# Eight context tiles of the second block's first gate and up products, computed in the first block

### Which function is being tuned?

```python
# first block: l = 0
x = x + 0.5 * swiglu(rms_norm(x, ffn1_norm), ...)              # "f1"
h = rms_norm(x, mix_norm); proj = h @ w_in                     # "win"
x = x + concat([gdn_mixer(...), dilated_mixer(...)]) @ w_out   # convs, band attention, delta rule
x = x + 0.5 * swiglu(rms_norm(x, ffn2_norm), ...)              # "f2"
x = rms_norm(x, final_norm)

# second block: h = x (latent), hc = ctx (context), l = 0, 1
mod  = silu(c) @ w_ada[l] + b_ada[l]          # 9 x 1024 shifts, scales, gates
modc = silu(c_ctx) @ w_ada[l] + b_ada[l]
h  = h  + 0.5 * gt1  * (silu(u @ w1) * (u @ w3)) @ w2,  u  = ada_norm(h, g_ffn1, sh1, sc1)    # "f10"
hc = hc + 0.5 * cgt1 * (silu(uc @ w1) * (uc @ w3)) @ w2, uc = ada_norm(hc, g_ffn1, csh1, csc1)
...
```

### What does the change do?

Of the second block's first feed-forward, the context half of the gate and up products of tiles 14 to 21 is computed in the first block, when the weights of these tiles are fetched and split a second time. Tile 14 stands at the border between the first feed-forward and the mixer, tiles 15 to 19 are tasks at the end of the mixer's list, tile 20 goes with the delta rounds, tile 21 stands at the border ahead of the second feed-forward. For this the context's norm is computed at the end of the first feed-forward, into a buffer that lies over the modulation's vectors and row slots; so modulation rows 0 to 15 are made in the first feed-forward (12 before), the other 8 of the first block in the second one, and the vectors are loaded again. The eight products are held where the context input lies in X, copied by DMA to HB, and the input is loaded again. Later, tiles 14 to 21 run with 256 columns, and ScalarE and VectorE form the context half's high and low parts from HB.

```diff
-ADA = {"f1": 12, "f2": 12, "f10": 48, "f20": 48, "f11": 24, "f21": 0}
-
-ADAS = {"f1": 28, "f2": 25, "f10": 27, "f20": 27, "f11": 27, "f21": 28}
+ADA = {"f1": 16, "f2": 8, "f10": 48, "f20": 48, "f11": 24, "f21": 0}
+
+ADAS = {"f1": 25, "f2": 25, "f10": 27, "f20": 27, "f11": 27, "f21": 28}
+
+
+FIRST = 14
+
+ADA10 = [2] * (FIRST - 1) + [1, 0] * ((NF - FIRST) // 2) + [3, 3, 3, 3, 2, 2, 2]
...
-        self.last_ada, self.hold = None, ((0, 70), (0, 71))
+        self.last_ada, self.hold = None, ((0, 14), (0, 15), (0, 70), (0, 71))
...
+            if (l, b) in ((0, 15), (0, 23)):
+                self.add("derive", key=(0, 0), arg="gate" if b == 23 else "norm")
+            elif b % 24 == 23:
                 self.add("derive", key=(l, b // 24))
...
-        turns, share = 0, lambda i: min(i * ADA[p] // ADAS[p], ADA[p])
+    def ffn(self, p, n, begun, gate, old, stat=None, beside=None, aside=iter(())):
+
+        turns, share = 0, lambda i: sum(ADA10[:i]) if p == "f10" else min(i * ADA[p] // ADAS[p], ADA[p])
         junk = self.TM.take(5, 6)
         for j in range(NF):
-            g, u = (begun.get((p, x, j)) or self.gemm((p, x, j), [(p + x, k, 128 * j, 128) for k in range(8)], n)
-                    for x in "gu")
+            cols = 256 if p == "f10" and j >= FIRST else n
+            g, u = (begun.get((p, x, j)) or self.gemm((p, x, j), self.tile(p, x, j), cols) for x in "gu")
             t = self.TM.get()
-            self.add("ffn_h", key=(p, j), n=n, b=g, b2=u, t=t, need=old)
+            self.add("ffn_h", key=(p, j), n=cols, b=g, b2=u, t=t, need=old, arg=cols < n)
             self.PS.done(g, ("silu", (p, j)))
             self.PS.done(u, ("hm", (p, j)))
             self.TM.done(t, ("hl", (p, j)))
             if j:
                 self.ada(share(turns + 1) - share(turns), junk)
                 turns += 1
+            next(aside, None)
         self.add("exp_table")
...
+        roots = []
+        stat = self.ffn("f1", 256, dict(zip(keys, self.pair(keys, wts, 256, need))), None, (), aside=self.context(roots))
+        rc = roots[0]
+
+        stat, rb, wts = self.border(stat, FIRST, [("win", k, 128 * j, 128) for k in range(8) for j in range(2)])
         need = self.norm_to_u("mix_norm", rb, self.lastU)
-        rc, stat = self.mix1(wts, need)
-        wts = self.fetch(self.first_of("f2"))
-        rb = stat.rsqrt(D)
+        stat = self.mix1(wts, need)
+        stat, rb, wts = self.border(stat, NF - 1, self.first_of("f2"))
         need = self.norm_to_u("ffn2_norm", rb, self.lastU)
         keys = [("f2", "g", 0), ("f2", "u", 0)]
         begun = dict(zip(keys, self.pair(keys, wts, 256, need)))
         norm = ("n10", 0, 0, ("mm", ("f2", "u", NF - 1)), "U1")
         stat = Stat(self, "f2", 256, "sq2")
-        stat = self.ffn("f2", 256, begun, None, (("mm", ("wout", 7)),), stat, self.ada_half(*norm, 1, rc))
+        stat = self.ffn("f2", 256, begun, None, (("mm", ("wout", 7)),), stat, self.ada_half(*norm, 1, rc), self.restore())
...
+    def context(self, roots):
+
+        for _ in range(9):
+            yield
+        stat = Stat(self, "c0", 256)
+        for k in range(8):
+            stat.add_("XC", k, ("x2", 0))
+            yield
+        for _ in range(5):
+            yield
+        roots.append(stat.rsqrt(D, o=256))
+        for _ in range(6):
+            yield
+        half = self.ada_half("nc", 0, 0, ("ada", (0, 15)), "UC", 1, roots[0])
+        for some in (4, 4):
+            for _ in range(some):
+                next(half)
+            yield
+
+    def restore(self):
+
+        yield
+        self.add("rows", need=(("mm", ("fc", "u", NF - 1)),))
+        self.add("cs_load", need=(("mm", ("fc", "u", NF - 1)),))
+        self.add("cs", key=1)
+        self.add("hb", need=(("hm", ("fc", NF - 1)), ("mm", ("wout", 7))))
+        for _ in range(3):
+            yield
+        self.add("x_again", need=(("x2", "hb"),))
+
+    def fill(self, j):
+
+        need = tuple(("ul", ("nc", k, 1)) for k in range(8))
+        wts = [self.weights(self.tile("f10", x, j)) for x in "gu"]
+        b, b2 = self.PS.get(), self.PS.get()
+        self.gemm(("fc", "g", j), None, 256, x="UC", need=need, wts=wts[0], b=b)
+        yield
+        self.gemm(("fc", "u", j), None, 256, x="UC", need=need, wts=wts[1], b=b2)
+        t = self.TM.get()
+        self.add("fill_h", key=("fc", j), b=b, b2=b2, t=t)
+        self.PS.done(b, ("silu", ("fc", j)))
+        self.PS.done(b2, ("hm", ("fc", j)))
+        self.TM.done(t, ("hm", ("fc", j)))
+        yield
+
+    def border(self, stat, j, pieces):
+        work = self.fill(j)
+        next(work)
+        wts = self.fetch(pieces)
+        rb = stat.rsqrt(D)
+        next(work)
+        return stat, rb, wts
...
+        def fill(j):
+            yield from PS.room(2)
+            yield from TM.room()
+            work = self.fill(j)
+            next(work)
+            yield split + (("P", 2750),)
+            yield from TM.room()
+            next(work)
+            yield split + (("P", 2750), ("A", 2950), ("D", 420))
+
+        def filler(j):
+            for _ in range(20):
                 yield
-            for k in range(8):
-                stat.add_("XC", k, ("x2", 0))
-                yield
-            yield
-            yield
-            roots.append(stat.rsqrt(D, o=256))
+            yield from self.fill(j)
...
-        order = "c0 c1 q0 q4 v b0 b1 o0 c2 c3 q1 q5 b2 b3 o1 c4 c5 c6 c7 s0 s1 q2 q6 b4 b5 o2 u0 u1 u2 u3 k0 k1 q3 q7 b6 b7 o3 c8 c9 c10 c11 s2 d w0 w1 g0 g1"
-        kinds = dict(c=conv, g=gate, q=attn_qk, b=band, o=band_out, s=conv_silu, u=unit, k=lambda i: by_token(i, 4, "K"),
+        order = "c0 c1 q0 q4 v b0 b1 o0 c2 c3 q1 q5 b2 b3 o1 c4 c5 c6 c7 s0 s1 q2 q6 b4 b5 o2 u0 u1 u2 u3 k0 k1 q3 q7 b6 b7 o3 c8 c9 c10 c11 s2 d w0 w1 g0 g1 x15 x16 x17 x18 x19"
+        kinds = dict(c=conv, x=fill, g=gate, q=attn_qk, b=band, o=band_out, s=conv_silu, u=unit, k=lambda i: by_token(i, 4, "K"),
...
-        for _ in rounds([*[delta(o, d) for o in range(2) for d in range(2)], gates(), context()], 6):
+        for _ in rounds([*[delta(o, d) for o in range(2) for d in range(2)], gates(), filler(NF - 2)], 6):
...
+    HI, LO = {}, {}
+    with ExitStack() as st:
+        HI["UC"], LO["UC"] = sb("UCH", [128, 8, 256], F32R, st), sb("UCL", [128, 8, 256], F32R, st)
     CS, w_ada = sb("CS", [128, 2, 1024]), sb("w_ada", [128, 2, 1024])
...
+                if s.arg:
+                    w.wait_ge(*at("x2", "hb"))
+                    act.activation(HI[p][:, j, 256:512], HB[:, j - FIRST, :], ACT.Copy)
+                act.activation(HI[p][:, j, 0:s.n], TM(s.t, s.n), ACT.Copy).then_inc(*up("hh", s.key))
+            elif k == "fill_h":
+                w.wait_ge(*at("mm", ("fc", "g", s.key[1])))
+                w.each(s.t.after)
+                act.activation(TM(s.t, 256), PS(s.b, 256), ACT.Silu).then_inc(*up("silu", s.key))
...
+                if s.arg:
+                    w.wait_ge(*at("x2", "hb"))
+                    dve.tensor_tensor(LO[p][:, j, 256:512], HB[:, j - FIRST, :], HI[p][:, j, 256:512].bitcast(F32), ALU.subtract)
+                dve.tensor_tensor(LO[p][:, j, 0:s.n], h, HI[p][:, j, 0:s.n].bitcast(F32),
+                                  ALU.subtract).then_inc(*up("hl", s.key))
+            elif k == "fill_h":
+                w.wait_ge(*at("silu", s.key))
+                w.wait_ge(*at("mm", ("fc", "u", s.key[1])))
+                dve.tensor_tensor(X[:, s.key[1] - FIRST, 256:512], TM(s.t, 256), PS(s.b2, 256),
+                                  ALU.mult).then_inc(*up("hm", s.key))
...
+            elif s.kind == "cs_load":
+                w.each(s.need)
+                sp.dma_start(CS[:].rearrange("p v k -> p (v k)"),
+                             bass.AP(tensor=cvec.tensor, offset=0, ap=[[0, 128], [1, 2048]])).then_inc(*landed("cvec", 1))
+            elif s.kind == "hb":
+                w.each(s.need)
+                sp.dma_start(HB[:], X[:, :, 256:512]).then_inc(*landed("x2", "hb"))
+            elif s.kind == "x_again":
+                w.each(s.need)
+                sp.dma_start(X[:, :, 256:512], xs[:, :, 256:512]).then_inc(*landed("x2", 1))
```

More of the change, by code:

```diff
@@ L405, in begin_ffn, with tile @@
                           [self.first_of(p), [(p + "g", k, 128, 128) for k in range(8)]], order, need, first_st)
+    def tile(self, p, x, j):
+        return [(p + x, k, 128 * j, 128) for k in range(8)]
     def down(self, p, m):
         return [(p + "d", k, 128 * m, 128) for k in range(NF)]
-    def ffn(self, p, n, begun, gate, old, stat=None, beside=None):
-        turns, share = 0, lambda i: min(i * ADA[p] // ADAS[p], ADA[p])
+    def ffn(self, p, n, begun, gate, old, stat=None, beside=None, aside=iter(())):
+        turns, share = 0, lambda i: sum(ADA10[:i]) if p == "f10" else min(i * ADA[p] // ADAS[p], ADA[p])
         junk = self.TM.take(5, 6)
         for j in range(NF):
```

(82 more changed lines are left out.)

7 lines of the change are left out of this document (2 added, 5 removed).

### Where does the old version spend its time?

How to read it: one execution, slowest core, us unless ns; L and a number is a source line. 1 busy time by engine, 2 the same in 40 slices (tenths; PEclk the granted TensorE clock), 3 DMA queues, 4 the chain that set the end, 5 groups by cost and what they waited for, 6 DMA issues and landing times.

```text
span 2657.7 us, 38440 instructions
## 1 busy us (share of the span) xinstructions
PE 2567.2 (97%) x15728; PEld 2278.7 (86%) x15728; DVE 1668.7 (63%) x2629; ACT 1105.1 (42%) x1720; POOL 66.1 (2%) x60
## 2 busy tenths in 40 slices
PE   7998898999999999999999999999999999998998
PEld 7998798999888888778888888889888888888998
DVE  6767645777677665656644777655555446776655
ACT  5446654555322224444243422224222225655553
POOL 0001031000000000000000000000000000010000
PEclk9999999999999999999999999999999999999999
DMA  7775202675555543112222455553444423244554
GB/s 260 234 233 183 83 17 68 208 238 178 167 182 186 177 144 100 58 40 72 96 90 84 135 185 179 177 170 113 136 140 139 133 97 133 84 132 157 178 192 148
DMA packets 109536, 380.44 MB, mean 143 GB/s; under 512 B 11952, under 2 KB 15792, under 8 KB 108976
## 3 DMA queue, kind: packets, MB, share of 16 engines
q1 hardware_dynamic: 108352, 372.80, 42.6%
q10 hardware_dynamic: 1008, 5.18, 0.5%
HBM read 376.88 MB, written 1.05 MB: 142 GB/s over the span
## 4 chain that ended last, share of the span: by engine, by line
PE 89%; DVE 5%; ACT 3%; issue 2%; DMA 0%; SPq 0%; ACTq 0%; DVEq 0%
PE B L1497 26%; PE B L1498 25%; PE B L1499 25%; DVE w_lo L2126 2%; ACT w_hi L1819 1%; PE B L1758 1%; PE B L1741 1%; PE B L1512 1%; PE B L1651 1%; PE B L1513 1%; PE B L1664 1%; PE B L1514 1%; PE B L1748 1%; DVE AC L2371 1%; DVE TMP L2153 0%
## 5 line engine op out<-in xcount | busy, mean ns | idle before, releaser
L1497 PE MATMUL B<-U,w_hi 128*128 128x256 f32 (+1 forms) x2896 | 958.3, 331 | 7.7 <-DVE w_lo L2126 7.5
L1498 PE MATMUL B<-U,w_hi 128*128 128x256 f32 (+1 forms) x2896 | 950.1, 328 | 0.0
L1499 PE MATMUL B<-U,w_lo 128*128 128x256 f32 (+1 forms) x2896 | 950.0, 328 | 0.0
L2126 DVE TENSOR_TENSOR w_lo<-w_raw,w_hi 128x1024 fp32r<-128x1024 f32 (+3 forms) x583 | 683.6, 1185 | 391.9 <-ACT w_hi L1819 391.2
L1819 ACT ACTIVATE w_hi<-w_raw 128x1024 fp32r<-128x1024 f32 (+3 forms) x583 | 590.2, 1018 | 491.8 <-PE B L1499 470.4
L1497 PEld LDWEIGHTS B<-U,w_hi 128*128 128x128 f32 x2896 | 545.6, 188 | 64.3 <-issue 7.4
L1498 PEld LDWEIGHTS B<-U,w_hi 128*128 128x128 f32 x2896 | 545.5, 188 | 52.4 <-issue 1.5
L1499 PEld LDWEIGHTS B<-U,w_lo 128*128 128x128 f32 x2896 | 545.5, 188 | 51.9
L1497 PE MATMUL B<-HHf,w_hi 128*128 128x256 f32 (+1 forms) x1122 | 363.8, 324 | 1.7 <-DVE w_lo L2126 1.6
L1499 PE MATMUL B<-HHf,w_lo 128*128 128x256 f32 (+1 forms) x1122 | 362.9, 323 | 0.0
L1498 PE MATMUL B<-HLf,w_hi 128*128 128x256 f32 (+1 forms) x1122 | 362.9, 323 | 0.0
(11 more groups left out here) (355 smaller groups left out, 2537.9 us busy)
## 6 DMA issues: line engine op xcount, KB each, us to landing
w_raw<-in_w SPq DMA_DIRECT2D x504, 512.0 KB, 4.2
w_ada<-in_w SPq DMA_DIRECT2D x144, 512.0 KB, 3.3
w_raw<-in_w SPq DMA_DIRECT2D x58, 384.0 KB, 3.4
w_raw<-in_w SPq DMA_DIRECT2D x8, 320.0 KB, 2.8
X<-in_x SPq DMA_DIRECT2D x2, 1024.0 KB, 9.7
w_raw<-in_w SPq DMA_DIRECT2D x8, 256.0 KB, 2.7
BW<-in_bias ACTq DMA_DIRECT2D x1, 1536.0 KB, 10.3
K<-in_consts ACTq DMA_DIRECT2D x2, 640.0 KB, 4.5
```

The costliest lines, as they stand in the source:

```text
L1497: pe.matmul(o, hi, xh, start=i == 0 and s.start, stop=False)
L1498: pe.matmul(o, hi, xl, start=False, stop=False)
L1499: e = pe.matmul(o, lo, xh, start=False, stop=i == last and s.stop)
L2126: dve.tensor_tensor(w_lo[:, plan.slot[u], 0:n], w_raw[:, plan.ring[u], 0:n], w_hi[:, plan.slot[u], 0:n].bitcast(F32), ALU.subtract).then_i ...
```

### What were the times without the change?

| | |
|---|---|
| median of 3 runs | 2664.79 us (2658.33 to 2680.1) |
| profiled execution | 2659.51 us, span 2657.7 us |
| TensorE busy | 2567.2 us (97%), 15728 matmuls |
| VectorE busy | 1668.7 us (63%) |
| ScalarE busy | 1105.1 us (42%) |
| mean DMA rate | 143 GB/s |

### What did the forecast say?

The prediction took TensorE to bound the kernel. It summed 17 (mixer) + 10 (borders) + 3 (clock) + 2 (delta rounds) + 2 (mixer's clock) - 4 (losses) = 30 us gained, so 2634 us, range 2614 to 2657.

### Did it help?

| | before | after |
|---|---|---|
| median | 2659.24 us (2658.05 to 2680.1, 7 runs) | 2690.3 us (2682.75 to 2701.12, 7 runs) |
| ratio to before | | 1.01, 95% interval 1.0077 to 1.0124 |
| profiled execution, span | 2657.7 us | 2699.3 us |

The change costs 31 us in the medians; the ratio, which takes all runs, is 1.0%, some 27 us.

What follows compares the result with a forecast made beforehand.

Steps and rivals of the forecast that it cites:

- The moved work is 43.2 us on either side: Second block's first feed-forward to first block: 8 tiles x 48 matmuls x 112 ns, 43.2 us, costing the same anywhere.
- The mixer recovers 17 of 27 us, and 2 more from the clock: Mixer: five tiles (27 us) recover 17 us from 30 to 35 us of room; its slow 10 us may give 2.
- The borders recover 10 us and the clock gives 3: Borders: two tiles, 10.8 us, fit almost free, recovering 10 us; a busier engine keeps its clock, 3 us more.
- The delta rounds recover 2 us: Delta rounds at 360 to 400 us: already full, so only 2 us recovered.
- The second block and the first feed-forward lose 4 us: VectorE's load in the second block's last eight 5.4 us tiles, and the fuller first feed-forward, lose 4 us.
- The strongest way to the other side: In-order VectorE and ScalarE delay mixer chains: mixer grows 27 plus 10 us, second block stalls, 2675 us; slower given 0.07.

### Why was the prediction wrong?

It forecast a gain of 30 us, 2634 us, and the change took 2690.3 us, 31 us above the 2659.24 us of the kernel before. (The 30 us were taken off a median of three runs, 2664.79 us; over seven it was 5.6 us lower.) The main cause has two parts. First, the moved products filled almost no idle time: against the same kernel with no product moved, they made the first block 52.3 us longer up to its second feed-forward, and the second block's feed-forward gave back 36.7 us. Second, what was put around them costs time by itself: with all eight products moved back and only the context norm, the reloads and the new order of modulation rows kept, the kernel took 2680.1 us beside 2665.6 us, a ratio of 1.0062 (1.0043 to 1.008) to the kernel before, against 1.01 (1.0077 to 1.0124) for the whole change. The larger part of that is ScalarE standing 8.8 us for the reloaded vectors, with TensorE's low clock behind it: 9.0 us of the second feed-forward's time.

Point by point:

- *The moved work is 43.2 us on either side.* Mis-sized. (8 x 48 x 112 ns is 43.0 us; the 43.2 comes from an unrounded 112.4.) A 256-column matmul that reads the context buffer starts every 120 ns, not every 112 to 113 as those that read U, the normed input, in the first block. 384 of them are 46.1 us. The second block saved 384 times (227 - 120) ns, 41.1 us, and lost some of it again; its feed-forward fell by 34.4 us against the kernel before.
- *The mixer recovers 17 of 27 us, and 2 more from the clock.* This step failed, by the most. It took 30 to 35 us of room from the low count of matmuls, but TensorE was idle for only 15.0 of the mixer's 119.7 us, in waits of at most 4.7 us, and the text never asked whether the planner would put the tiles there. They stood in one piece of 31.0 us behind the mixer's tasks, which took 118.8 us before it against 119.7 us in the kernel before; the stretch grew by 33.2 us. With the five tiles taken back it fell by 27.8 us, the second block grew by 25.5 us, and the time did not change (2692.3 us). That the holes could be filled at all is also doubtful: with the tiles spread among the tasks the stretch stayed at 152.3 us with 15.4 us idle, and with 180 of their matmuls (21.6 us) left out it was 154.0 us with 26.7 us idle. A low number of matmuls in a stretch whose engines wait for each other in turn is not free time of TensorE. How much of this is the chains over VectorE and ScalarE, and how much the clock, which fell to 0.87 in the last of these runs, stays open. Nor did the mixer's clock rise: 0.97 before, 0.94 after.
- *The borders recover 10 us and the clock gives 3.* Failed. From the sum of squares to the end of the next products they grew by 3.4 and 4.1 us, for half a tile of 2.9 us in each. The other half runs ahead of them: at the first it came on top of a full TensorE, at the second on top of the mixer's end (next point). Behind the sums the filled tile's product waited in VectorE's order ahead of the norm. With the norm put first they took 11.8 and 12.6 us instead of 14.8 and 14.5 us. Against the 11.4 and 10.4 us of the kernel before, the 2.9 us of products inside each then cost 0.4 us at the first border, whose clock was 1.00 instead of 0.70, and 2.2 us at the second. So an order on another engine kept the mechanism from working; put right, it hid the half tile at the first border and little of it at the second. The clock did rise with the change, from 0.70 to 0.91 and from 0.84 to 0.93, but both borders grew all the same.
- *The delta rounds recover 2 us.* They grew by 5.1 us for a tile of 5.8 us, and the mixer's end by 0.5 us for half a tile. But the context norm had left the delta rounds: with no product moved the two stretches together took 127.6 us, 130.1 us before and 135.7 us with the change. So 8.7 us of products cost 8.1 us there, and next to nothing was recovered.
- *The second block and the first feed-forward lose 4 us.* Too small. The second block's feed-forward had a TensorE wait of 2.3 us at 880 us, where VectorE worked off two modulation rows (four operations of 1.2 us) ahead of the next low splits, and a granted clock of 0.83 in 880 to 890 us behind it. The first feed-forward grew by 8.4 us, 2.9 of it the half tile and some 3.5 a slower pace of TensorE (told at the end); with no product moved it was still 6.1 us longer than before, some 4 of it that pace.
- *Nothing was said of the reload.* This term was missing from the sum. The diff showed that the vectors are loaded again and that ScalarE applies silu to them, in order ahead of its splits. That is where the unforeseen loss lay: the second feed-forward went from 177.2 to 193.5 us. With the silu alone put two tiles later it took 179.7 us and the kernel 2681.2 us, 9 us less in the median. (Some 5 us of the stage's 193.5 is again the slower pace; at the same pace the wait is worth 9.0 us.) The loads were not the trouble: with the silu late they moved at 345 GB/s while TensorE ran at full pace.
- *The strongest way to the other side* had the mixer grow by 37 us and the second block stall, 2675 us. The mixer did grow by 33.2 us, but in the solid block and not through delayed chains, and the second block's longest stall was 2.3 us. The 2690.3 us lie 15 us beyond it, and the reload, for which this way had no term either, is a part of that.

### What carries over to other kernels?

Before pricing work as a filler, find in the planner's rules where it will be issued, and on every engine, since an in-order engine that waits for the filler's end holds back what the filler was to cover. A load that an engine waits for in order holds back all that stands behind it in that queue (here 8.8 us of a load of about 9.5, and then TensorE's slower clock); try the consumer later before the load smaller. Compare the room with TensorE's idle time, not with its count of matmuls. And run the scaffolding of a change without its payload: here it cost about half of the loss, or more (14.5 of 31 us by the medians, 0.62% of 1.0% by the ratios).

### What did the runs show of the hardware?

**Three paces of one matmul at full clock.** The program's last feed-forward is the same code in all kernels, and TensorE is busy without a break in most of it. The first row is of the kernel before, the second of the changed one, at a granted clock of 1.00:

```profile
2500.00:2540.00 40.00, 40.00 (x355) 40.00 (x354) 24.56 (x30) 19.20 (x29) 0.00 (x0) 1.00 0.58 197
```

```profile
2540.00:2580.00 40.00, 40.00 (x342) 40.00 (x341) 23.50 (x29) 18.96 (x29) 0.00 (x0) 1.00 0.55 185
```

That is 113 or 117 to 118 ns a matmul, and 183.8 against 190.3 us for the stage. It does not go with the moved products: in the traces with five tiles back, with them among the tasks, with the norm first and with nothing moved this stage ran at the faster pace, in those with the late silu and with matmuls left out at the slower one. In the one change of pace inside a stage that was followed, it came at a short wait of TensorE: after a gap of 0.4 us at 580.8 us, the second feed-forward went on at the slower pace. In the first feed-forward the kernel before has almost none of the slower pace and all seven others have 2 to 5 us of it; whether the change brings that about, one trace of each can't tell. So in the profiled execution after the change about 15 us of the 41.6 (3 in the first, 5 in the second and 7 in the last feed-forward, from the excess over 113 ns of each start) are this pace, more than the 10 us by which the traces differ beyond the medians, and a part of the spread from 2682.75 to 2701.12 us may be. What sets it was not tried.

The third pace, 120 ns, belongs to the context buffer in every trace that has these products, and to the half-width passes of the second block. The changed kernel:

```profile
349.82 0.28 PE L1577 MATMUL B<-UCL,w_hi 128*128 128x256 f32 x1
349.94 0.28 PE L1578 MATMUL B<-UCH,w_lo 128*128 128x256 f32 x1
350.06 0.28 PE L1576 MATMUL B<-UCH,w_hi 128*128 128x256 f32 x1
```

The Trainium skill, page "TensorE: Matmul & The Clock Gate", section "Back-to-back issue gap", puts an isolated gap at columns / 2.4 + 2.5 ns; by that formula 256 columns would take 109 ns, an estimate. The traces have 113, 118 and 120 ns, and they decide.

**Fewer matmuls, slower clock.** With 180 matmuls left out of the mixer the granted clock of its stretch fell from 0.96 to 0.87 and the kernel was no faster. The clock varies on its own as well: the same mixer had 0.94, 0.98 and 0.99 in the changed kernel, in that with the late silu and in that with the norm first, and took 152.9, 150.4 and 147.9 us. An experiment that takes work from TensorE can also change its clock, and must be read with it.
